# Rows scaled ahead of plain transposes, high and low activation parts in one matmul, and a last chunk taken by halves

### What is the reference?

```python
for layer in range(2):
    u = _rmsnorm(x, norm_mix[layer])
    proj = u @ w_in[layer]
    ...                                   # mLSTM, dilated attention
    mem_n = _rmsnorm(mem, norm_mem[layer])
    h_x = _memory_attention(q_x, mem_n, w_mem_kv[layer])
    ...                                   # branches merged by gates
    x = x + merged @ w_out[layer]
    u = _rmsnorm(x, norm_ffn[layer])
    if layer % 2 == 0:                    # D_FF = 2816
        x = x + (silu(u @ wg) * (u @ wu)) @ wd
    else:                                 # top 2 of 8 experts, 3584 wide
        x = x + _moe_swiglu(u, moe_router, moe_w_gate, moe_w_up, moe_w_down)
return _rmsnorm(x, norm_final)
```

### What was edited?

It has four parts. (1) A norm multiplies its rows by their scales on VectorE and ScalarE, and TensorE then transposes the scaled rows with plain transposes; the diagonal matrices go. For the second layer the memory rows are scaled again with the scales kept from the first. (2) The four small loads of channel constants move from SyncE's queue, ahead of the first weight chunk, to ScalarE's; ScalarE also takes the squares of the first 128 memory rows. (3) In the dense gate and up, the high and low activation parts lie side by side and go through one matmul of 512 columns against the high weights; a matmul of 256 columns for the low weights adds to its first half. VectorE then sums the two halves from PSUM, and SiLU and the product read SBUF. (4) The last down chunk of the last expert is computed for the first 512 output columns and then for the second, and the high part of y's first half waits for the first half alone.

```diff
+        xT2 = at("xT_parts", [P, 2, KT, S], f32r)
+        xthi, xtlo = xT2[:, 0, :, :], xT2[:, 1, :, :]
...
-            eng.dma_start(cwn[0:NCW, :], conv_qk.rearrange("l j (c p) -> (l j c) p", p=P)).then_inc(consts_loaded, 16)
-            for i, g in enumerate((norm_mem, norm_mix, norm_ffn)):
-                eng.dma_start(cwn[NCW + i * L * KT:NCW + (i + 1) * L * KT, :], g.rearrange("l (c p) -> (l c) p", p=P))\
-                    .then_inc(consts_loaded, 16)
...
+            eng.dma_start(cwn[0:NCW, :], conv_qk.rearrange("l j (c p) -> (l j c) p", p=P)).then_inc(consts_loaded, 16)
+            for i, g in enumerate((norm_mem, norm_mix, norm_ffn)):
+                eng.dma_start(cwn[NCW + i * L * KT:NCW + (i + 1) * L * KT, :], g.rearrange("l (c p) -> (l c) p", p=P))\
+                    .then_inc(consts_loaded, 16)
...
+                    if a["m"] == 0:
+                        eng.wait_ge(rstd_ready, 1)
+                        act(mem[:, 0, :], mem[:, 0, :], scale=rstd_mem[:, 0:1]).then_inc(scaled_act, 1)
+                elif kind == "stats" and a["n"] == 0:
+                    eng.wait_ge(mem_loaded[0], 16)
+                    for h in range(2):
+                        cols = slice(h * HC, (h + 1) * HC)
+                        act(xn[:, 0, cols], mem[:, 0, cols], ACT.Square, scale=D ** -0.5, accum_out=ss[:, 0, h:h + 1])\
+                            .then_inc(mem_squares, 1)
+                elif kind == "stats" and a["n"] == 2:
+                    eng.wait_ge(rstd_ready, n_rstd[2])
+                    act(xs[:, 0, :], x[:, 0, :], scale=rstd[:, 0:1]).then_inc(scaled_act, 1)
...
+                    eng.wait_ge(gate_sum, p + 1)
+                    act(sg[:, p % 2, :], sg[:, p % 2, :], ACT.Silu).then_inc(silu_done, 1)
...
+                if not alone:
+                    eng.wait_ge(chunk_used, e * EC + (NDC + (r * E + 1) * EC))
                 if alone:
                     eng.wait_ge(y_stored, 16 * E)
                     for h in range(2):
+                        if h:
+                            eng.wait_ge(chunk_used, e * EC + (NDC + (r * E + 1) * EC))
+                        else:
+                            eng.wait_ge(y_half, own(r, e))
                         act(yhi[:, h * HC:(h + 1) * HC], ps[:, 6 + h, :]).then_inc(m_yhi, 1)
...
+            def mm_parts(bank, a, b2, first, last):
+                eng.matmul(ps[:, bank, :].rearrange("p (b s) -> p b s", b=2), a[0], b2, start=first, stop=False)
+                return eng.matmul(ps[:, bank, 0:S], a[1], b2[:, 0, :], start=False, stop=last)
...
-                src, rd = (mem, rdm) if a["src"] == "mem" else (x, rdx)
-                if a["n"] == 3 * L - 1:
-                    keep_warm(16)
-                eng.wait_ge(rstd_ready, a["rstd"])
-                if a["src"] == "mem":
-                    if a["n"]:
-                        eng.wait_ge(mem_reloaded, 16 * (a["n"] // 3))
-                    else:
-                        for t in range(TT):
-                            eng.wait_ge(mem_loaded[t], 16)
+                src = mem if a["src"] == "mem" else xs
+                if a["n"] in (0, 2):
+                    eng.wait_ge(scaled_act, 1 + (a["n"] == 2))
+                if a["n"] == 3:
+                    eng.wait_ge(mem_scaled, TT)
+                else:
+                    eng.wait_ge(scaled_dve, n_rstd[a["n"]])
                 if a["tr"]:
                     eng.wait_ge(tr_lo, a["tr"])
                 if a["n"] == 4:
                     eng.wait_ge(y_read, 4)
                 for q in range(KT // 2):
-                    for i in range(2):
-                        for t in range(TT):
-                            last = eng.matmul(ps[:, 4 + q, (i * TT + t) * P:(i * TT + t + 1) * P],
-                                              src[:, t, (2 * q + i) * P:(2 * q + i + 1) * P], rd[:, t, :],
-                                              start=True, stop=True)
-                    last.then_inc(tr_psum, 1)
+                    transposes(4 + q, src, (2 * q, 2 * q + 1))
...
-                    if p >= 2:
-                        eng.wait_ge(silu_done if kind == "gate" else hid_done, p - 1)
-                    b = (2 * p + (kind == "up")) % 4
+                    if p:
+                        eng.wait_ge(gate_sum if kind == "gate" else up_sum, p)
+                    b = 2 * (kind == "up")
                     for f in range(2):
                         for k in range(KT):
                             xt_part(a, f == 0, k)
-                            last = mm3(ps[:, b, f * S:(f + 1) * S], parts(w, slice(None), k, slice(f * P, (f + 1) * P)),
-                                       parts(XT, slice(None), k), k == 0, k == KT - 1)
+                            last = mm_parts(b + f, parts(w, slice(None), k, slice(f * P, (f + 1) * P)), xT2[:, :, k, :],
+                                            k == 0, k == KT - 1)
...
+                    halves_first = alone and k == EC - 1
+                    order = [(i, h) for i in range(2) for h in range(2)]
+                    for i, h in sorted(order, key=lambda ih: ih[::-1]) if halves_first else order:
                         kk = 2 * part + i
                         hT = parts((eThi, eTlo), slice(None), j % 2, slice(kk * P, (kk + 1) * P))
-                        for h in range(2):
-                            last = mm3(ps[:, 6 + h, :], hT, parts(w, slice(None), i, slice(h * HC, (h + 1) * HC)),
-                                       j == 0 and kk == 0, j == NJ - 1 and kk == 3)
+                        last = mm3(ps[:, 6 + h, :], hT, parts(w, slice(None), i, slice(h * HC, (h + 1) * HC)),
+                                   j == 0 and kk == 0, j == NJ - 1 and kk == 3)
+                        if halves_first and (i, h) == (1, 0):
+                            last.then_inc(y_half, 1)
...
+            def summed(dst, bank):
+                return eng.tensor_reduce(dst.rearrange("p (f s) -> p f s", f=2),
+                                         ps[:, bank:bank + 2, :].rearrange("p f (b s) -> p f s b", b=2), AX.X, ALU.add)
...
-                src, rd = (mem, rdm) if n_ == 0 else (x, rdx)
+                src, dst, r = (mem, mem, rstd_mem) if n_ == 0 else (x, xs, rstd)
+                here = range(1, TT) if n_ == 0 else range(TT)
                 if n_ % 3 != 2:
-                    for t in range(TT):
+                    for t in here:
                         if n_ < 2:
                             eng.wait_ge((x_loaded if n_ else mem_loaded)[t], 16)
                         for h in range(2):
                             last = mean_square(src, t, h)
                     link(last)
+                    if n_ == 0:
+                        eng.wait_ge(mem_squares, 2)
                 else:
                     eng.wait_ge(squares, 4 * (n_ // 3 + 1))
-                row_scale()
-                if n_ == 0:
-                    eng.wait_ge(ident_made, 1)
-                for t in range(TT):
-                    last = ts(rd[:, t, :], ident[:, :], rstd[:, t:t + 1], None, ALU.mult)
-                last.then_inc(rstd_ready, 1)
+                link(stt(var[:, :], ss[:, :, 0], EPS, ss[:, :, 1], ALU.add, ALU.add))
+                rsqrt(r[:, :], var[:, :], nt[:, :], nti[:, :], range(2))
+                link(tt(nt[:, :], r[:, :], r[:, :], ALU.mult))
+                link(stt(nt[:, :], nt[:, :], -0.5, var[:, :], ALU.mult, ALU.mult))
+                stt(r[:, :], nt[:, :], 1.5, r[:, :], ALU.add, ALU.mult).then_inc(rstd_ready, 1)
+                eng.wait_ge(rstd_ready, n_rstd[n_])
+                for t in range(1 if n_ in (0, 2) else 0, TT):
+                    last = ts(dst[:, t, :], src[:, t, :], r[:, t:t + 1], None, ALU.mult)
+                last.then_inc(scaled_dve, 1)
...
+                elif kind == "scale_mem":
+                    eng.wait_ge(mem_reloaded, 16 * (l + 1))
+                    for t in range(TT):
+                        ts(mem[:, t, :], mem[:, t, :], rstd_mem[:, t:t + 1], None, ALU.mult).then_inc(mem_scaled, 1)
...
+                elif kind == "gate":
+                    p = a["p"]
+                    eng.wait_ge(chunk_used, a["c"] + 1)
+                    summed(sg[:, p % 2, :], 0).then_inc(gate_sum, 1)
                 elif kind == "up":
                     p = a["p"]
                     eng.wait_ge(chunk_used, a["c"] + 1)
+                    summed(hh[:, p % 2, :], 2).then_inc(up_sum, 1)
+                    eng.wait_ge(up_sum, p + 1)
                     eng.wait_ge(silu_done, p + 1)
-                    tt(hh[:, p % 2, :], ps[:, (2 * p + 1) % 4, :], sg[:, p % 2, :], ALU.mult).then_inc(hid_done, 1)
+                    tt(hh[:, p % 2, :], hh[:, p % 2, :], sg[:, p % 2, :], ALU.mult).then_inc(hid_done, 1)
```

More of the change, by code:

```diff
@@ L166, in mixer_plan @@
             for q in range(2):
+                if l < L - 1 and (h, q) == (0, 1):
+                    step("scale_mem", l=l)
```

(23 more changed lines are left out.)

### What did one profiled run look like?

How to read it: one execution, slowest core, us unless ns; L and a number is a source line. 1 busy time by engine, 2 the same in 40 slices (tenths; PEclk the granted TensorE clock), 3 DMA queues, 4 the chain that set the end, 5 groups by cost and what they waited for, 6 DMA issues and landing times.

```text
span 1792.4 us, 24408 instructions
## 1 busy us (share of the span) xinstructions
PE 1764.7 (98%) x9409; PEld 1508.2 (84%) x9409; DVE 1368.2 (76%) x1282; ACT 1069.3 (60%) x914; POOL 66.9 (4%) x88
## 2 busy tenths in 40 slices
PE   8999999999999999999999999999999999999997
PEld 7998888999999988887888888888888888888875
DVE  7677557454556775577888888888888888888897
ACT  5543444444345434437777677686686776866774
POOL 2000000200000000001420000000000000000100
PEclk9999999999999999999999999999999999999999
DMA  6544445965545444467999999999999999999994
GB/s 222 186 146 160 141 142 193 354 198 188 188 151 179 152 157 139 158 207 252 398 395 375 389 382 375 388 371 375 378 381 380 378 368 385 384 372 377 396 394 154
DMA packets 246811, 506.64 MB, mean 283 GB/s; under 512 B 11344, under 2 KB 64720, under 8 KB 246736
## 3 DMA queue, kind: packets, MB, share of 16 engines
q1 hardware_dynamic: 241376, 486.20, 75.9%
q0 software_dynamic: 4352, 15.74, 2.3%
q10 hardware_dynamic: 1008, 3.67, 0.5%
HBM read 489.85 MB, written 15.73 MB: 282 GB/s over the span
## 4 chain that ended last, share of the span: by engine, by line
PE 90%; DVE 4%; ACT 4%; issue 2%; DMA 0%; ACTq 0%; SPq 0%; DVEq 0%
PE ps L1040 28%; PE ps L1042 27%; PE ps L1041 27%; PE ps L1046 4%; ACT w_hi_new L773 2%; DVE w_lo L1518 1%; PE ps L1402 1%; ACT w_hi L773 1%; PE ps L1268 1%; DVE w_lo L1513 1%; PE ps L1219 0%; DMA raw<-in_w_mem_kv_dram 0%; DVE w_lo_new L1518 0%; PE ps L1062 0%; PE ps L1388 0%
## 5 line engine op out<-in xcount | busy, mean ns | idle before, releaser
L773 ACT ACTIVATE w_hi<-raw 128x2048 fp32r<-128x2048 f32 x316 | 590.1, 1897 | 128.3 <-PE ps L1042 77.0
L1518 DVE TENSOR_TENSOR w_lo<-raw,w_hi 128x2048 fp32r<-128x2048 f32 x192 | 432.8, 2287 | 61.3 <-ACT w_hi L773 61.2
L1513 DVE TENSOR_TENSOR w_lo<-raw,w_hi 128x2048 fp32r<-128x2048 f32 x121 | 277.0, 2292 | 175.6 <-ACT w_hi L773 175.2
L1041 PE MATMUL ps<-w_lo,xe_hi 128*128 128x512 f32 x640 | 249.1, 389 | 0.0
L1518 DVE TENSOR_TENSOR w_lo_new<-raw_new,w_hi_new 128x2048 fp32r<-128x2048 f32 x96 | 217.0, 2287 | 24.0 <-ACT w_hi_new L773 23.9
L1040 PE MATMUL ps<-xT_hi,w_hi 128*128 128x256 f32 x736 | 211.6, 288 | 0.0
L1041 PE MATMUL ps<-xT_lo,w_hi 128*128 128x256 f32 x736 | 208.2, 283 | 0.0
L1042 PE MATMUL ps<-xT_hi,w_lo 128*128 128x256 f32 x736 | 208.2, 283 | 0.0
L1040 PE MATMUL ps<-w_hi,xe_hi 128*128 128x512 f32 x480 | 190.8, 397 | 1.6 <-DVE w_lo L1518 1.6
L1042 PE MATMUL ps<-w_hi,xe_lo 128*128 128x512 f32 x480 | 187.3, 390 | 0.0
L773 ACT ACTIVATE w_hi_new<-raw_new 128x2048 fp32r<-128x2048 f32 x96 | 179.8, 1914 | 1.9 <-DMA raw_new<-in_moe_w_gate_dram 1.2
(11 more groups left out here) (336 smaller groups left out, 2983.8 us busy)
## 6 DMA issues: line engine op xcount, KB each, us to landing
raw<-in_moe_w_up_dram SPq DMA_DIRECT2D x96, 1024.0 KB, 6.6
raw<-in_moe_w_down_dram SPq DMA_DIRECT2D x80, 1024.0 KB, 6.3
raw<-in_moe_w_gate_dram SPq DMA_DIRECT2D x64, 1024.0 KB, 6.6
raw<-in_w_in_dram SPq DMA_DIRECT2D x62, 1024.0 KB, 5.1
raw_new<-in_moe_w_gate_dram SPq DMA_DIRECT2D x48, 1024.0 KB, 6.5
raw_new<-in_moe_w_down_dram SPq DMA_DIRECT2D x32, 1024.0 KB, 6.9
raw_new<-in_moe_w_up_dram SPq DMA_DIRECT2D x16, 1024.0 KB, 6.8
raw<-in_ffn_w_gate_dram SPq DMA_DIRECT2D x11, 1024.0 KB, 5.3
```

Source lines behind the costliest of these rows:

```text
L773: return eng.activation(dst, src, func, **kw)
L1041: eng.matmul(dst, a[0], b[1], start=False, stop=False)
L1513: tt(lo[c % RAW][:, 0:kt * n_], raw[c % RAW][:, 0:kt * n_], hi[c % HI][:, 0:kt * n_].bitcast(f32), ALU.subtract).then_inc(lo_done, 1)
L1518: tt(lo_moe[m % MRAW][:, :], raw_moe[m % MRAW][:, :], hi_moe[m % MHI][:, :].bitcast(f32), ALU.subtract)\
```

### How long did it take before?

| | |
|---|---|
| time, median of 3 runs | 1792.53 us (1792.44 to 1792.61) |
| profiled execution: its time | 1794.22 us |
| profiled execution: span | 1792.4 us |
| granted TensorE clock, mean | 0.996 of full |
| PE busy | 1764.7 us (98%) |
| PEld (weight load) busy | 1508.2 us (84%) |
| DVE (VectorE) busy | 1368.2 us (76%) |
| ACT (ScalarE) busy | 1069.3 us (60%) |
| chain that ended last | PE 90%, DVE 4%, ACT 4%, issue 2% |

### What was expected?

The prediction took TensorE to bound the kernel in the feed-forward. It summed 4.5 (feed-forward), 1.5 (start) and 1.4 (end) to 7.4 us less, giving 1785.1 us, range 1782.0 to 1789.0.

### Faster or slower?

About level: a run takes 0.22% less time than it did.

The changed kernel takes 1789.01 us (median of 15 runs, 1787.67 to 1790.63) against 1792.53 us before (15 runs): a ratio of 0.9978, 95% interval 0.9971 to 0.9985. That is 3.5 us less, a little under half of the forecast 7.4, at the upper edge of the range (1789.0). The runs of after lie 3.0 us apart, those of before 1.5 us.

A forecast was written before the change was run, and what follows sets the result against it.

The forecast's parts named there:

- the plain transposes are as many as the matmuls they replace and should take as long: In the norms on TensorE: plain transposes equal the replaced diagonal matmuls in number and time, so no gain was counted.
- scaling whole rows lengthens the norms by about a microsecond, hidden except in the first: In the norms: scaling rows adds about a microsecond each, hidden everywhere but the first norm.
- The joint matmuls: Dense gate and up: 512 plus 256 columns (0.3477 us) replace three of 256 (0.3606 us); 352 triples give 4.5 us.
- The two sums of VectorE: Feed-forward, two added sums per round: estimated 1.2 us each, fitting because VectorE works 8.28 of the 17 us.
- The start: First weight chunk, requested at about 1.73 instead of 3.88 us: up to 2.1 us earlier, counted as 1.5 us.
- the memory rows' norm would be the next limit: At the start: behind the earlier first weight chunk, this norm limits next, so only 1.5 us was counted.
- The end: Last down chunk: y's first half is ready six matmuls earlier, its two additions of 0.76 us leave the end: 1.4 us.
- Strided sums of over 3 us: Feed-forward: VectorE's sums delay the next low parts, each of eleven rounds stretches 1 us, about 1796 us; chance of slower 0.05.

### Why the prediction had the right side and twice the size

The kernel gained 3.5 us (1792.53 to 1789.01) where 7.4 were forecast, from 4.5 in the feed-forward, 1.5 at the start and 1.4 at the end. The right side is luck: it came from a gain that the forecast counted as nothing. With that gain taken back the kernel took 1795.26 us against 1792.75 us for the kernel before in the same series (ratio 1.0010, 1.0001 to 1.0019). Of the 7.4 us counted, some 1.4 us came by the traces (2.0 in the feed-forward and 1.0 at the end, less 1.6 lost at the start), and a wait at the entrance to the feed-forward, which the forecast did not have, cost more than that.

- **The main cause of the measured gain is the norms' transposes, which the forecast counted as neutral.** The step "the plain transposes are as many as the matmuls they replace and should take as long" failed. The float32 matmul against the diagonal is two records on TensorE (32 per norm), the transpose one (16): 3.73 against 1.9 us. TensorE is the limit at three of the norms, so this is 1.8 us each, 5.4 us. With these three norms transposed twice the kernel took 1795.26 us, 6.3 us more (5.8 by the means), and the whole gain was gone.
- **What ate it: the entrance to the feed-forward.** The step "scaling whole rows lengthens the norms by about a microsecond, hidden except in the first" failed, not by the length of the scaling (1.15 us on ScalarE) but by its place in ScalarE's order. ScalarE waits for the scales 3.03 us and makes the next weight chunk's high part only afterwards, so TensorE waits 3.0 us before the first gate matmul; before there was no wait. The lead of 2.0 us is down to 0.3 us there. In the profiled execution the granted clock then is 0.50 (1.2 instead of 2.4 GHz) up to about 333.6 us, which costs another 2.5 us: the first two gate and up pairs took 25.03 us, and 22.48 us when dummy matmuls kept TensorE busy through the wait. With x's rows scaled on VectorE the wait fell to 1.1 us, the clock held, and the kernel took 1787.01 us, 2.0 us less (1.5 by the means; the intervals overlap). By the Trainium skill, "TensorE: Matmul & The Clock Gate", Part 1, the clock is gated by TensorE's recent activity and the moment of change is not tied to the kernel's start. The traces agree with the first: the clock fell in all four kernels that waited 3.0 us and in none of the three that did not. The unequal cost of the same wait, 1.3 to 2.5 us over the first two gate and up pairs, would fit the second.
- **The joint matmuls: right in mechanism, too large in size.** One fixed cost less per product was forecast as 4.5 us. Alone on the kernel before they gave 1.75 us (0.9990, 0.9981 to 0.9999), and taken out of the changed kernel 2.7 us. A round of gate and up fell from 11.51 to 11.29 us, where the sum wanted 11.13 (32 pairs of one matmul of 512 and one of 256 columns, 0.3477 us each): such a pair takes 0.353 us. Also, the down chunk grew from 5.47 to 5.50 us. So 0.19 us per round was saved, 2.1 us over 11, less 0.4 us of waiting in the first rounds, where the stores of zero rows fill the DMA queues.
- **The two sums of VectorE** take 1.22 us each, as estimated, and they are hidden.
- **The start: lost instead of won.** The forecast gave 1.5 us for an earlier request of the first weight chunk. It was requested 2.16 us earlier and landed 0.28 us earlier. In the first 12 us the DMA queues moved 3.11 MB before and 3.08 MB after, so the earlier request brought in no more data; what held the transfers back is not shown. That the memory rows' norm would be the next limit was right, but not its size: the scaled memory rows came last, behind the chunk's high part on ScalarE, and the first weight matmul started at 17.48 us instead of 16.66. With the two swapped on ScalarE it started at 16.41 us.
- **The end: 1.0 us instead of 1.4.** The forecast let two additions leave the end. All four still come after the last matmul: the first half's scatter starts 0.2 us behind the last product, when that half's low part is ready, and VectorE takes the low part of the second half ahead of the first addition. What left is the first half's high and low part, which now run under the last products.
- **Strided sums of over 3 us,** the way to a slower kernel, did not occur: they took 1.22 us.

By the profiled executions, as an estimate: -5.4 (norms) - 2.0 (feed-forward, 1.6 to 2.1) - 1.0 (end) + 0.8 (start) + 1.7 (entrance: 9.0 us from the last addition to x to the first gate matmul before, 10.7 after) + 2.5 (its low clock), and 0.8 us more up to the memory scores, where the first matmuls run at half speed (0.213 us for 256 columns), adds up to -2.6 us, near the 2.4 us between the profiled execution of after (1790.15) and the median of before. An execution of after that kept the clock would lie 2.5 us lower, at 1787.6 us, and the lowest of the 15 is 1787.67 us, but no trace shows such a one. The profiled execution of before has a low clock of its own (0.60 from 822 to 824 us and 0.54 from 824 to 826, in the routing), that no trace of another kernel here has. The lead of after grows by 1.5 us across it, about the 1.7 us by which that execution (1794.22 us) lies over its median.

### What carries over to other kernels?

Before pricing a swap of instructions, count the records of both forms in the trace, not the calls in the program: the same 16 calls were 32 matmuls in one form and 16 in the other. When work moves to another engine's queue, look at what that queue did while it now waits. A step placed ahead of a weight split holds up the split, and less work on TensorE there turned into an idle stretch and a lower clock. An earlier request for a transfer is worth only what the landing time moves.

### What was not expected of the hardware?

- Matmuls of 256 columns follow each other at 0.120 us (11.51 us for 96) and those of 512 at 0.2275 us, which leaves 13 to 14 ns per matmul beside the columns at 2.4 GHz. The Trainium skill, "TensorE: Matmul & The Clock Gate", Part 1, has about 2.5 ns there for bf16 matmuls on a warm array. These rows, of fp32r operands, differ, and the measurement decides.
- In the joint rounds a matmul of 512 columns is followed by the next after 0.236 us at most times, and after 0.230 us up to about 360 us (the joint matmuls alone on the kernel before), with a granted clock of 1.00 in both. The first down matmuls behind gate and up are slow too, in both kernels: up to 0.240 us for some ten of the 24 behind a joint round, up to 0.236 us for some five before, and 0.227 us for the later ones. The DMA traffic does not settle it: 0.230 us stands beside some 410 GB/s, but with x's rows on VectorE also beside 236 GB/s. The cause stays open; gate and up take 0.16 us more per round than one fixed cost less would give (11.29 against 11.13 us).
- The granted clock of a window can miss a low stretch. In the windows of after, the row of 18 to 19 us has 1.00, while its matmuls of 256 columns stand 0.21 us apart (18.04, 18.25, 18.46 us in the chain of waits), not 0.12:

```profile
18.00:19.00 1.00, 1.00 (x7) 1.00 (x6) 1.00 (x3) 1.00 (x3) 0.00 (x0) 1.00 1.06 389
```
